# A decoder layer on eight cores: the order of scaled chunks, the queue of result rows and the room of the MLP input

## The edit

Four things are moved:

- The first half's scaled chunks and the eviction of z come before most of the second half's norm sums, and the second half's norm product on TensorE comes behind the z tile and not behind the g tile.
- The second half of the first pass's MLP input (`u2s`) has a room of its own, in the F tensor, where one of the pooling buffers (zx3) overlaps it.
- Result rows of the first pass are stored by ScalarE's queue, within quads 96 to 103. SyncE's queue only loads rows there, and loads the four parts of rawU later and in another order.
- At quad 96 the norm products of the first pass's result come behind the third plain output (before, behind the second).

```diff
-    u2s = sb(P0, [128, 16, 512], FP16, "u2s")
+    u2s = [sb(P0, [128, 16, 512], FP16, "u2s0"), sb(F0 + 16384, [128, 16, 512], FP16, "u2s1")]
...
-                        if kind == "g":
+                        if kind == "z":
                             e.wait_ge(dve_done, T.at("dve", "a0", 1, 15))
                             ones_sum(("N1", 0, 1), xacc[1], "act")
...
-                        if n == 96 and o == 1:
+                        if n == 96 and o == 2:
                             e.wait_ge(dve_done, T.at("dve", "fs", 95, 3))
                             for h in (1, 0):
                                 ones_sum(("NF", 0, h), facc[h], "act", 6 + h)
...
+                    if s == 1 and j == 3 and h == 0:
+                        e.wait_ge(u2_kept[1], 32)
                     e.activation(out=z_half(j, h), in_=bk.rearrange("q (p t) -> q p t", p=2), func=AF.Copy).then_inc(
...
+            def send_row(r):
+                h, k = tail_chunk(r)
+                e.wait_ge(dve_done, T.at("dve", "fin", h, k))
+                e.dma_start(out=out_d[k][:, cols(0, h)], in_=rowH[r % 7]).then_inc(f_kept[r % 7], 16)
...
                     if n == 96:
                         plain_into_f(0)
+                        send_row(0)
                     continue
                 copy_out(n, "P1", 0, 0)
                 if n == 97:
                     for o in (1, 2, 3):
                         plain_into_f(o)
+                        send_row(o)
...
+                if 96 < n < 104:
+                    send_row(4 * (n - 96))
+                    send_row(4 * (n - 96) + 1)
                 copy_out(n, "P7", 2, 0)
+                if 96 < n < 104:
+                    send_row(4 * (n - 96) + 2)
+                    send_row(4 * (n - 96) + 3)
...
-            for k in range(1, 8):
-                x_sum(1, k)
             for k in range(12, 16):
                 raw_u(1, k)
-            for k in range(8, 16):
-                x_sum(1, k)
             for k in range(16):
                 scaled(0, k)
+                if k % 4 == 3:
+                    x_sum(1, k // 4 + 1)
             raw_evict("z", 0)
+            for k in range(5, 16):
+                x_sum(1, k)
...
             e.wait_ge(act_done, T.at("act", "NH", 0, 1))
-            e.wait_ge(u2_kept, 32)
+            e.wait_ge(h_kept[0], 64)
+            e.wait_ge(dve_done, T.at("dve", "u2", 0, 0, 15))
             for k in range(16):
-                mlp_input(0, 1, k, u2s[:, k, :])
+                mlp_input(0, 1, k, u2s[1][:, k, :])
             for j in range(8):
                 if j == 0:
-                    e.wait_ge(dve_done, T.at("dve", "u2", 0, 1, 15))
-                    e.wait_ge(u2_kept, 64)
+                    e.wait_ge(u2_kept[0], 32)
                 pool(j)
...
-            for r in range(32):
-                h, k = tail_chunk(r)
-                e.wait_ge(dve_done, T.at("dve", "fin", h, k))
-                e.dma_start(out=out_d[k][:, cols(0, h)], in_=rowH[r % 7]).then_inc(f_kept[r % 7], 16)
-                if r >= 2 and r + 5 < 32:
-                    row_h(r + 5)
-                if r in (9, 14, 19, 24):
-                    load_raw("U", hid_d[1][16:32], [(r - 9) // 5])
+            for r in range(7, 32):
+                row_h(r)
+                if r in (19, 23, 26, 29):
+                    load_raw("U", hid_d[1][16:32], [{19: 2, 23: 3, 26: 0, 29: 1}[r]])
```

More of the change, by code:

```diff
@@ L282, in build_program @@
         st_out = [semaphore(f"st_out{i}") for i in range(4)]
-        u2_kept = semaphore("u2_kept")
+        u2_kept = [semaphore(f"u2_kept{i}") for i in range(2)]
         h_kept = [semaphore(f"h_kept{i}") for i in range(4)]
@@ L1396, in vector @@
                 chain(0, c, 2)
-                mlp_input(0, 0, c - 20, u2s[:, c - 20, :])
+                mlp_input(0, 0, c - 20, u2s[0][:, c - 20, :])
             for k in range(14, 16):
-                mlp_input(0, 0, k, u2s[:, k, :])
+                mlp_input(0, 0, k, u2s[0][:, k, :])
             glu(6)
@@ L1624, in keep_u2 @@
                 e.dma_start(out=u2_d[8 * g:8 * g + 8].rearrange("k p t -> p k t")[:, :, h * 512:(h + 1) * 512],
-                            in_=u2s[:, 8 * g:8 * g + 8, :]).then_inc(u2_kept, 16)
+                            in_=u2s[h][:, 8 * g:8 * g + 8, :]).then_inc(u2_kept[h], 16)
             def load_raw(name, src, parts=range(4)):
@@ L1681, in sync @@
                 shuffle_b(1, i)
-            e.wait_ge(u2_kept, 64)
+            for h in range(2):
+                e.wait_ge(u2_kept[h], 32)
             e.wait_ge(mm_done, T.at("mm", "gb", 1, 15, 1))
```

## What the kernel has to compute

```python
def rms_norm(x, g):
    return x * rsqrt(mean(x * x, axis=-1) + 1e-6) * g

u = rms_norm(h, g_pre_mix)
z_pool, v_conv, g_conv, gate_a, gate_b = split(u @ w_in)   # 1024, 1024, 1024, 2048, 2048
y_a = causal_multiscale_pool(z_pool, w_pool_grp, pool_scale) @ w_pool_out
y_b = silu(layer_norm(causal_conv31(v_conv * sigmoid(g_conv)))) @ w_conv_out
m = sigmoid(gate_a) * y_a + sigmoid(gate_b) * y_b
h += rms_norm(m @ w_o, g_post_mix)
u2 = rms_norm(h, g_pre_mlp)
f = square(relu(u2 @ w_up)) @ w_down
h += rms_norm(f, g_post_mlp)
```

## Where the time went without the edit

| What | Before |
|---|---|
| time, median of 3 runs | 3049.79 us |
| the three runs | 3047.31, 3049.79, 3406.55 us |
| the profiled execution | 3042.74 us |
| its span, slowest core (core 6) | 3040.9 us |
| spans of all cores | 3015.1 to 3040.9 us |
| mean granted TensorE clock of the cores | 0.980 to 0.989 |
| TensorE busy | 2935.4 us, 97% of the span |
| VectorE busy | 1468.2 us, 48% |
| ScalarE busy | 1021.1 us, 34% |
| bytes moved by transfers | 424.99 MB, 140 GB/s in the mean |

### One profiled run, no edit

The page is one execution under the profiler, slowest core; times in us unless marked ns, Lnnn a source line. Parts: engine busy times, 40 slices in busy tenths (PEclk is TensorE's granted clock), DMA queues, the critical chain, the costliest instruction groups (busy, mean ns, idle before and its releaser), DMA issues.

```text
span 3040.9 us, 41154 instructions; the slowest of 8 cores (3015.1 to 3040.9 us)
## 1 busy us (share of the span) xinstructions
PE 2935.4 (97%) x14114; PEld 1378.5 (45%) x14244; DVE 1468.2 (48%) x2154; ACT 1021.1 (34%) x1791; POOL 124.5 (4%) x239
## 2 busy tenths in 40 slices
PE   5999999999989999999999999999999999899997
PEld 2445544444445544444444444444444444344446
DVE  5522123735671124434665535333345678555637
ACT  3122253233422350135555555555311123111133
POOL 0000000000000000000000000000000000000000
PEclk9999999999999999999999999999999999789998
DMA  6546757568965646435997686776755674984675
GB/s 169 104 85 108 121 95 176 112 151 182 252 134 102 123 84 137 94 67 127 209 206 149 131 189 126 131 133 131 168 119 112 139 163 87 229 201 86 136 153 166
DMA packets 187162, 424.99 MB, mean 140 GB/s; under 512 B 19408, under 2 KB 113872, under 8 KB 157008
## 3 DMA queue, kind: packets, MB, share of 16 engines
q0 software_dynamic: 33840, 245.91, 47.6%
q1 hardware_dynamic: 112512, 136.07, 14.8%
q10 hardware_dynamic: 40608, 40.39, 4.1%
HBM read 588.47 MB, written 71.30 MB: 217 GB/s over the span
## 4 chain that ended last, share of the span: by engine, by line
PE 83%; DMA 8%; DVE 4%; issue 2%; SPq 1%; ACT 1%; ACTq 0%; DVEq 0%; POOLq 0%
PE pb L525 40%; PE pb L329 34%; PE pb L606 3%; DMA hid_keep<-st 3%; PE pb L534 2%; DMA out<-rowH 2%; PE pb L378 2%; DMA u_keep<-u2s 1%; DVE pt L951 1%; SPq L1596 1%; PE pb L341 1%; DMA f<-x 1%; DMA pB<-pBp 1%; PE pb L388 0%; DMA slot<-w_in 0%
## 5 line engine op out<-in xcount | busy, mean ns | idle before, releaser
L329 PE MATMUL pb<-u,slot 128*128 128x512 bf16 x4311 | 952.8, 380 | 13.3 <-ACT gsa L678 7.8
L329 PEld LDWEIGHTS pb<-u,slot 128*128 128x128 bf16 x4416 | 431.6, 98 | 526.0 <-issue 12.7
L525 PE MATMUL pb<-rawH,wslot 128*128 128x512 f16 x1952 | 452.6, 385 | 9.5 <-ACT qp L822 9.5
L822 ACT ACTIVATE qp<-pb 128x512 f32<-128x512 f32 x342 | 202.7, 593 | 669.3 <-PE pb L525 663.8
L525 PE MATMUL pb<-rawU,wslot 128*128 128x512 f16 x1696 | 389.6, 383 | 0.2 <-ACT qp L822 0.2
L951 DVE TENSOR_TENSOR qp<-qp,pb 128x512 f32<-128x512 f32 x192 | 131.8, 687 | 389.0 <-ACT qp L822 242.1
L525 PEld LDWEIGHTS pb<-rawH,wslot 128*128 128x128 f16 x1952 | 192.9, 99 | 250.8 <-issue 45.5
L525 PEld LDWEIGHTS pb<-rawU,wslot 128*128 128x128 f16 x1696 | 167.1, 99 | 204.7 <-issue 18.5
L832 ACT ACTIVATE qp<-qp 128x512 f32<-128x512 f32 x192 | 120.9, 630 | 208.0 <-DVE qp L951 180.0
L525 PE MATMUL pb<-S4a,wslot 128*128 128x512 f16 x656 | 162.0, 392 | 14.2 <-DVE f L951 14.2
L839 ACT ACTIVATE st<-qp 128x512 f16<-128x512 f32 x256 | 154.4, 622 | 38.6 <-DMA hid_keep<-st 22.1
(11 more groups left out here) (173 smaller groups left out, 2803.0 us busy)
## 6 DMA issues: line engine op xcount, KB each, us to landing
wslot<-w_up POOLq DMA_DIRECT2D x64, 1024.0 KB, 11.2
slot<-w_in POOLq DMA_DIRECT2D x56, 1024.0 KB, 12.4
wslot<-w_dn POOLq DMA_DIRECT2D x56, 1024.0 KB, 10.0
hid_keep<-st ACTq DMA_DIRECT2D x256, 128.0 KB, 7.4
slot<-w_cv POOLq DMA_DIRECT2D x18, 1024.0 KB, 9.9
slot<-w_o POOLq DMA_DIRECT2D x16, 1024.0 KB, 7.9
h_keep<-f SPq DMA_DIRECT2D x16, 1024.0 KB, 18.5
rawH<-hid_keep SPq DMA_DIRECT2D x16, 1024.0 KB, 21.2
```

The lines of the kernel that those rows point to most:

```text
L329: inst = e.matmul(bk, lhsT=w[:, k * n + c0:k * n + c0 + 128], rhs=rhs(k), start=(k == 0), stop=(k == nk - 1))
L525: inst = e.matmul(bk, lhsT=wslots[n % 3][:, blk, k, :], rhs=rhs[:, k, :], start=(start and k == 0), stop=(k == 7), skip_group_check=not start)
L822: e.activation(out=qp[at % 6], in_=banks[3 * (n % 2) + src], func=AF.Copy).then_inc(act_done, T.up("act", "r%d" % (i + 1), n))
```

## Timing with the edit

New time over old: 0.9967, so close to no change.

| What | Changed kernel |
|---|---|
| time, median of 16 runs | 3042.62 us |
| kernel before, median of 16 runs | 3055.45 us |
| ratio to the kernel before | 0.9967, 95% interval 0.9953 to 0.9981 |
| profiled execution, span of its slowest core (core 7) | 3040.72 us, 3038.9 us |
| spans of all cores | 3018.0 to 3038.9 us |

The change makes the kernel faster by 0.33%, which is 0.0033 x 3055 = 10 us.

What follows compares the result with a forecast made beforehand. TensorE was taken to bound the kernel, working 97% of the span, so only waits and lowered clock could be won back. Start 7 + gates 10 + rows 7 + clock 8 = 32 us; 3049.8 - 32 = 3018 us, range 2994 to 3044 us.

Steps and rivals of the forecast that it cites:

- The start: Kernel start: eleven norm sums behind the eviction into zx bring it 8.6 us earlier; less a small norm-product wait, 7 us gain.
- The gates: Start of pass two's gates: own room lets pooling start some 20 us earlier; 7.8 us wait and some lowered clock go, 10 us.
- The rows: First eight quads of last quarter's sweep: ScalarE's queue lets stores go at once; half of 14.2 us waits won, 7 us.
- The clock: Windows at clock 0.83 and 0.81: over some 160 us costs about 30 us, of which 8 us were expected back.
- The norm products: The moved norm products on TensorE were counted as nothing.
- Slower by ScalarE's order: ScalarE, at unfinished rows' stores, holds copies and TensorE about 1 us at each of 32 rows; start's gain lost: about 3080 us.

Runs made afterwards that it cites:

- early stores in one queue: Changed kernel with row stores and rawU parts put back as before and each row load issued two rows later: 3085.34 us, ratio 1.0032.

## Review

### Why the prediction was right or wrong

The prediction gave 3018 us, 32 us less than before, and the measured gain is 10 us. The time lies in its range, near the upper end, and the direction was right, but the sum was three times too large. The step that failed most is the one on the result rows: it booked a gain of 7 us for storing them by ScalarE's queue, and the runs show a loss. The start and the clock were booked too high as well.

**The main cause.** The gain is small because the new handling of the rows took back a good part of what the rest of the change gave. With the rows' handling put back as it was (stores in SyncE's queue, rawU parts at their old places) and all else of the change kept, the kernel took 3032.44 us, ratio 0.994, against 3042.62 us and 0.9967 with the whole change; the mean span of the cores was 6.5 us shorter. With the stores alone moved to ScalarE's queue it was 6.5 us longer again, in executions timed beside these. The store by ScalarE's queue did bring the stores down, from 16.4 to 11.5 us from the finished row to its landing. But the loads, now beside them in another queue, rose from 10.3 to 16.3 us. A row buffer needs both, so the round trip of the seven buffers went from 30.0 to 33.0 us, and quads 96 to 103 from 140.9 to 154.9 us in the profiled executions, more than the 6.5 us that remain over more executions.

What the rest gave is read from stages, and no run took the start or the gates back alone. The start gave 1.9 us in the pair of traces and the gates 9.1 us over all eight kernels traced, while the kernel with only the rows put back gained 18 us by its ratio (12 to 25 us by the interval). So some 7 us of that gain have no stage to their name; the profiled execution of the kernel before was 8 us shorter in mean span than the ten executions timed beside the experiments, and may not show them.

The Trainium skill (DMA: Bandwidth & Descriptors, "Queues, rings and completion order") states that each DMA engine goes round the queues that have work for it, packet by packet. The Trainium skill (the same page, "Issuing engines are not separate DMA queues") states that starting transfers from several engines saves only the time of issuing. The traces fit both, though they do not show the turns themselves: the row stores left 3.9 us earlier and then took 11.2 us to land where they had taken 12.1, while the loads took 6.0 us more. With two queues the loads' 2 KB packets took 145 to 209 ns and the stores' 97 to 113 ns in the mean of a core; in one queue both together took 108 to 137 ns.

**The start: 7 us expected, 1.9 us measured.** The forecast was that the z eviction comes 8.6 us earlier. It did: it ended at 71.1 us where it had ended at 79.9 us (medians of the cores), and the z tile ended at 80.0 and not 89.0 us. The missed step is "the second half's norm product then waits a little". The eleven sums ended at 79.6 us, the product at 81.0 and its root at 82.5 us, where the root had been ready at 71.2 us. TensorE then waited 1.66 us for the root and 2.62 us for ScalarE's small evictions, and behind these waits and short products the clock was 0.51 of full speed from 84 to 91 us on core 7 (0.51 to 0.71 on the eight cores), which is nearly all at the 1.2 GHz level; in the kernel before, the same window of core 7 had 1.00. The second v tile ended only 1.6 us sooner by the medians. Work that moves behind a wait takes with it whatever waits for that work.

**The gates: 10 us expected, 5.3 us in the pair of traces, 9.1 us over all eight kernels.** The forecast was that the MLP input of the second half starts some 20 us earlier with a room of its own, and TensorE's wait for the gates goes. The input started at 824.8 and not 839.5 us, 14.7 us earlier. Three cores then had no wait at all: the stretch (pass two's z tiles and first gate tiles) took 80.8 us in them. In the others ScalarE's eviction into zx3, whose room overlaps the new one, waited for the store of that input. SyncE's queue in the changed kernel (core 7) shows why the store was late:

```profile
828.38 4.27 SPq L1639 DMA_DIRECT2D u_keep<-u2s  x1
832.75 25.83 SPq L1603 DMA_DIRECT2D aa<-av  x16
858.67 2.40 SPq L1639 DMA_DIRECT2D u_keep<-u2s  x2
```

The data were ready at 835.5 us; the queue issued sixteen small transfers for 25.83 us first, and the store landed at 869.25 us (859.70 + 9.55). TensorE waited 7.4 us for it. The stretch has a mean of 85.5 us over the six kernels with the own room (84.7 to 86.8) and 94.6 us over the two without (92.1 and 97.1), so the size was about right, and the wait that replaces the old one was left out of the sum.

**The rows: 7 us gain expected, a loss measured.** The forecast took from the chain of waits that rows come late because stores stand behind loads in one queue, and halved the gain because the DMA engines are busy. The first half was right, for stores left 4.2 us after their row and then 0.3 us. The missed step is that busy engines would only limit the gain: what the stores won, the loads lost, and somewhat more. The four 1 MB parts of rawU, which the prediction passed over, came to stand in a bunch among the last loads; the row load issued right behind one of them took 33.56 us (core 7, at 2640.73 us). With rawU's new order alone quads 96 to 103 took 145.4 us, with the stores' new queue alone 144.4 us, with neither 140.5 us.

**The clock: 8 us expected.** The forecast took a clock of 0.81 over some 160 us on core 6 for the price of its waits, put its cost at about 30 us, and expected 8 us back. Both steps are doubtful. In the same execution of the kernel before, the same window of core 0 had full clock, though its waits for VectorE's f were longer (23.6 us, core 6 14.2 us):

```profile
PE pb L525 <- DVE f L951: 23.6, 4, 9.0
```

```profile
core 0: us, PE busy (x) PEld busy (x) DVE busy (x) ACT busy (x) POOL busy (x), PEclk, DMA share, GB/s
2700.00:2740.00 40.00, 40.00 (x187) 18.16 (x186) 23.21 (x37) 6.57 (x11) 1.58 (x3) 1.00 0.76 149
```

So a core's own waits do not decide it. Only cores 6 and 7 had 0.81. In quads 96 to 103 it cost them nothing that shows (138.0 and 141.5 us, the other six 141.3 us in the mean): they worked more slowly and waited less. In quads 104 to 111 it cost some 12 us (110.1 and 111.8 us, the others 98.4 to 99.7). So the price was some 12 us on two cores and not 30.

In the changed kernel's profiled execution no core had it; with ScalarE's waits alone left in, cores 4 and 5 had it. The 3.0 us that the table shows for quads 104 to 111 are this. Whether the change brings them was not tested, and the times hint that it may: a core with 0.81 for this long has a mean clock of 0.981 or less over its span (0.980 and 0.981 for cores 6 and 7), and such a core is in none of the ten executions of the changed kernel, but in 5 of 10 and 9 of 11 of the kernel before, each of these sets on one chip. On the first of these two chips, 3 of 17 executions of variants with the start and the gates changed had one; on the second, 2 of 7 of the kernel before with the rows' part alone, and all six of the kernel with the start and the gates changed, one queue for the rows and each load issued two rows later. So the 8 us stay open.

The Trainium skill (TensorE: Matmul & The Clock Gate, Part 1) tells of a current limit that holds a whole die at 13/16 of the clock, which is 0.81. The level agrees, but here it held two cores of a die while the other two had 0.98 to 1.00 in the same window, and the measurement decides.

**The norm products: nothing expected.** The waits around them went from 8.7 + 1.2 to 7.2 + 3.1 us on TensorE in the two slowest cores, 0.4 us more. That held.

**Slower by ScalarE's order:** the prediction's way to a slower kernel was that ScalarE, standing at unfinished rows, would hold TensorE by about 1 us a row. The page of the profile does show a wait of 27.9 us for ScalarE's copies, but in its largest pieces VectorE itself stood for a row. With ScalarE's waits kept and its stores left to SyncE's queue, quads 96 to 103 took 144.2 us against 140.5 us without these waits, with 20 us between the cores and one execution: a small cost is possible, and wasn't separated.

**What stays open.** The rows' part alone, on the kernel before, left the time the same (ratio 0.999, 0.994 to 1.0039) and the stage at 143.6 us, while in the changed kernel it costs 6.5 us. Why it costs more there was not found. Whether the loads are long because the stores have a queue of their own, or because stores leave early, was only in part told apart: with early stores in one queue the loads took 11.6 us, but the rows went round more slowly. The 2.7 us in quads 0 to 63 were not tested either; with the change's other parts kept and the rows put back they were 785.4 us, near the 786.5 us of before, so that they are likely the spread of executions. Neither the start nor the gates were run with the rest left out.

### What to carry to other kernels

Where a few buffers go round between a load, a use and a store, count the whole round trip, leg by leg: a step that shortens one leg in another queue of the same busy DMA engines can be paid by the other leg. Price a move of work off the path with everything that waits for that work, and a new room with the release of whatever shares it and the order of the queue that stores it. Before a lowered clock is put down to waits, look at the same window in the other cores, and ask whether the stage was waiting for something else anyway.

### What the runs showed that was not expected

- With loads and stores of rows in two queues, the 2 KB packets of the loads took 145 to 209 ns in the mean of a core and those of the stores 97 to 113 ns. In one queue both together took 108 to 137 ns, and 128 to 160 ns when the stores left early.
- A load queue that rarely stands can be worse than one that often does: with loads issued 9.6 us after their buffer was free, both legs were short (11.6 and 10.7 us) and quads 96 to 103 were the longest of all, 162.1 us.
- The granted clock of 0.81 came in pairs of cores (6 and 7; 4 and 5; 0 and 1) in three of eight profiled executions, from quads 96 to 103 on, for about 140 to 160 us, while the other two cores of the same die were not held at it. In two of the three it cost nothing that shows in quads 96 to 103, where TensorE waited for rows anyway; in the third, with early stores in one queue, the two cores took 168.7 us where the others took 156.2 to 162.4 us. In the eight quads behind, it cost 12 to 19 us.
